# Last sums of two tiles by TensorE, and the last expert's up and down weights in two transfers each

## The diff under test

For tile 0, TensorE adds the rows of `xres` by products with the identity into the PSUM that holds the sums of experts 30 and 31, and the norm reads that PSUM. For tile 2, TensorE also adds the gathered rows, by products with a diagonal matrix of the gates (`sample_gate`), and the norm reads PSUM. Tile 1 keeps its order. Expert 31's up and down weights come in two transfers each; its products wait for the first half, and in their middle for the second. The last expert's products now stand behind TensorE's read of the count and inside the branch that it decides.

```diff
 def load(e, x, kind, half_in=None):
+    k = src.shape[1] if half_in is not None else 0
+    if half_in is not None:
+        sp.dma_start(expert_block(x, kind)[:, 0:k // 2, :], src[:, 0:k // 2, :]).then_inc(half_in, 16)
+    sp.dma_start(expert_block(x, kind)[:, k // 2:, :], src[:, k // 2:, :]).then_inc(e_in[(3 * x + kind) % SLOTS_W], 16)
-    sp.dma_start(expert_block(x, kind), src).then_inc(e_in[(3 * x + kind) % SLOTS_W], 16)
...
+def add_rows(t, opens):
+    for half in range(2):
+        for ps in [slice(0, 64), slice(64, 128)][0:ROWS[t] // 64]:
+            mm(last_sums[t][half][ps, :], ident[ps, ps], xres[ps, t, half * 512:(half + 1) * 512], start=opens, stop=False)
+
+def add_gated_sample(k):
+    pe.wait_ge(yg_in[2][k], 16)
+    for half in range(2):
+        last = mm(last_sums[2][half], sample_gate[k], ygat[0:NS_TOK, 2, k, half * 512:(half + 1) * 512], start=False, stop=k == 1)
+    return last
+
+def last_expert_alone():
+    base, x = NE - SLOTS_W, SLOTS_W - 1
+    pe.wait_ge(sample_gate_ready, 1)
+    add_rows(2, True)
+    product(base, x, 1, False, last_up_in)
+    last_rows(0, 0, True, False)
+    turn_act(NE - 1, 1)
+    last_rows(0, 1, True, False)
+    down(base, x, False, last_down_in)
+    last_rows(0, 2, False, False)
+    pe.wait_ge(summed, 2)
+    add_rows(0, False)
+    last_rows(1, 0, False, True).then_inc(xfin_ready[0], 1)
+    last_rows(1, 2, False, False).then_inc(sample_added, 1)
+    last_rows(1, 1, False, True).then_inc(last_added, 1)
+    pe.wait_ge(sample_added, 1)
+    add_gated_sample(0)
+    add_gated_sample(1).then_inc(xfin_ready[2], 1)
...
 experts(0)
 most = pe.value_load(cnti[0:1, 0:1], min_val=0, max_val=NTOK)
 with pe.If(most > SLOTS):
+    last_expert_of_round()
...
+with pe.Else():
+    last_expert_alone()
...
 sum_both(0)
 sum_both(1)
-add_last(0, xfin_ready)
-sum_both(2)
-add_last(1, xfin_ready)
-add_last(2, xfin_ready)
+dve.wait_ge(summed, 4)
+add_last(1, 1, xfin_ready[1])
 for t in range(TILES):
     final(t)
```

More of the change, by code:

```diff
@@ L280, in build @@
         pA = [ctx.enter_context(nc.psum_tensor(f"pA{b}", [P, 512], F32)) for b in range(2)]
-        pTr = [ctx.enter_context(nc.psum_tensor(f"pTr{b}", [P, 512], F32)) for b in range(2)]
+        pTr_both = ctx.enter_context(nc.psum_tensor("pTr", [P, 1024], F32))
+        pTr = [pTr_both[:, b * 512:(b + 1) * 512] for b in range(2)]
         pS = [ctx.enter_context(nc.psum_tensor(f"pS{b}", [P, 1024], F32)) for b in range(2)]
-        last_sums = [[pS[0][:, 0:512], pS[0][:, 512:1024]], [pTr[0][:, :], pTr[1][:, :]],
-                     [pA[0][0:NS_TOK, :], pA[1][0:NS_TOK, :]]]
+        last_sums = [[pS[0][:, 0:512], pS[0][:, 512:1024]], [pA[0][:, :], pA[1][:, :]],
+                     [pTr[0][0:NS_TOK, :], pTr[1][0:NS_TOK, :]]]
+        final_rows = [pS[0][:, :], xres[:, 1, :], pTr_both[0:NS_TOK, :]]
+        sample_gate = [pT[0:NS_TOK, k * NS_TOK:(k + 1) * NS_TOK] for k in range(2)]
         prompt_s = [pS[1][:, 0:512], pS[1][:, 512:1024]]
@@ L325, in build @@
         e_in = [sem(f"e_in{s}") for s in range(SLOTS_W)]
+        last_up_in = sem("last_up_in")
+        last_down_in = sem("last_down_in")
         pe_passed = sem("pe_passed")
@@ L403, in build @@
         summed = sem("summed")
-        xfin_ready = sem("xfin_ready")
+        xfin_ready = [sem(f"xfin_ready{t}") for t in range(TILES)]
+        sample_gate_ready = sem("sample_gate_ready")
+        sample_added = sem("sample_added")
         root_done = sem("root_done")
@@ L557, in _, with load @@
             sp.dma_start(brb[:, NG:], i["b_router2"][0].partition_broadcast(P)).then_inc(router_in, 16)
-            def load(e, x, kind):
+            def load(e, x, kind, half_in=None):
                 name = {GATE: "w_exp_gate", UP: "w_exp_up", DOWN: "w_exp_down"}[kind]
@@ L571, in load_gate, with load_down_before, load_up @@
                 load(e, x, GATE)
-            def load_down_before(n, e, x):
+            def load_down_before(n, e, x, half_in=None):
                 sp.wait_ge(up_read, n - 2)
-                load(e - 1, x - 1, DOWN)
-            def load_up(n, e, x):
+                load(e - 1, x - 1, DOWN, half_in)
+            def load_up(n, e, x, half_in=None):
                 sp.wait_ge(gate_read, n - 1)
-                load(e, x, UP)
+                load(e, x, UP, half_in)
             t_in(sp, "back", 1, TILES - 1)
@@ L605, in _ @@
                 load_up(e, e, e)
-            with sp.Fori(1, NE // SLOTS_W) as p:
+            with sp.Fori(1, NE // SLOTS_W - 1) as p:
                 for x in range(SLOTS_W):
@@ L610, in _ @@
                     load_up(p * SLOTS_W + x, p * SLOTS_W + x, x)
-            load_down_before(NE, NE, 0)
+            for e in range(NE - SLOTS_W, NE):
+                load_gate(e, e, e)
+                load_down_before(e, e, e)
+                load_up(e, e, e, last_up_in if e == NE - 1 else None)
+            load_down_before(NE, NE, NE, last_down_in)
             sp.wait_ge(slot_ready, 1)
@@ L1057, in _ @@
                 cs = slice(2 * n, 2 * n + 1)
-                act.wait_ge(xfin_ready, t + 1)
-                act.activation(oall[0:rows, t, :], xres[0:rows, t, :], ACT.Square, accum_out=ss[0:rows, cs]).then_inc(sq_done, 1)
+                act.wait_ge(xfin_ready[t], 1)
+                act.activation(oall[0:rows, t, :], final_rows[t], ACT.Square, accum_out=ss[0:rows, cs]).then_inc(sq_done, 1)
                 act.wait_ge(sq_done, n + 1)
@@ L1542, in transpose_rows, with product @@
                 last.then_inc(xt_ready, 1)
-            def product(base, i, x, picked=False):
+            def product(base, i, x, picked=False, half_in=None):
                 n, b = base + i, i % 2
@@ L1549, in product @@
                 kind = UP if x else GATE
-                pe.wait_ge(e_in[(3 * i + kind) % SLOTS_W], base * 6 + loads_of(i, kind))
+                if half_in is not None:
+                    pe.wait_ge(half_in, 16)
+                else:
+                    pe.wait_ge(e_in[(3 * i + kind) % SLOTS_W], base * 6 + loads_of(i, kind))
                 w = expert_block(i, kind)
                 for c in range(C):
+                    if half_in is not None and c == C // 2:
+                        pe.wait_ge(e_in[(3 * i + kind) % SLOTS_W], base * 6 + loads_of(i, kind))
                     if picked and c == C // 2:
@@ L1571, in turn_act, with down @@
                 last.then_inc(a_turned, 1)
-            def down(base, i, first=False):
+            def down(base, i, first=False, half_in=None):
                 n, b = base + i, i % 2
                 pe.wait_ge(at_ready, n + 1)
-                pe.wait_ge(e_in[(3 * i + DOWN) % SLOTS_W], base * 6 + loads_of(i, DOWN))
+                if half_in is not None:
+                    pe.wait_ge(half_in, 16)
+                else:
+                    pe.wait_ge(e_in[(3 * i + DOWN) % SLOTS_W], base * 6 + loads_of(i, DOWN))
                 if not first:
@@ L1581, in down @@
                 for f in range(FC):
+                    if half_in is not None and f == FC // 2:
+                        pe.wait_ge(e_in[(3 * i + DOWN) % SLOTS_W], base * 6 + loads_of(i, DOWN))
                     for half in range(2):
@@ L1606, in turn_last, with last_rows @@
                 last.then_inc(last_turned, 1)
-            def last_rows(e, t):
+            def last_rows(e, t, opens, closes):
                 pe.wait_ge(y_copied, NE - 1 + e)
@@ L1612, in last_rows, with last_expert_of_round @@
                     last = mm(last_sums[t][half], to_last[half * SLOTS:(half + 1) * SLOTS, e, OFF[t]:OFF[t] + ROWS[t]],
-                              ysb[half * SLOTS:(half + 1) * SLOTS, e, :], start=e == 0, stop=e == 1)
-                if e:
-                    last.then_inc(last_added, 1)
+                              ysb[half * SLOTS:(half + 1) * SLOTS, e, :], start=opens, stop=closes)
+                return last
[7 more added lines that the diff above has]
+                    last = mm(last_sums[2][half], sample_gate[k], ygat[0:NS_TOK, 2, k, half * 512:(half + 1) * 512], start=False, stop=k == 1)
+                return last
+            def last_expert_alone():
[16 more added lines that the diff above has]
+                add_gated_sample(1).then_inc(xfin_ready[2], 1)
+            def last_expert_of_round():
+                base, x = NE - SLOTS_W, SLOTS_W - 1
+                product(base, x, 1, False, last_up_in)
+                turn_act(NE - 1, 1)
+                down(base, x, False, last_down_in)
+                for t in range(TILES):
+                    last_rows(0, t, True, False)
+                    last_rows(1, t, False, True).then_inc(last_added, 1)
             def experts(r):
@@ L1632, in experts @@
                     base = NE - SLOTS_W
-                    for x in range(SLOTS_W):
+                    for x in range(SLOTS_W - 1):
                         expert(base, x, rows=x < SLOTS_W - 2)
[L1635 to L1641, removed]
+                    product(base, SLOTS_W - 1, 0)
```

(25 more changed lines are left out.)

## What the kernel has to compute

```python
eid = grp[:, None] * EXPERTS_PER_GROUP + top_i
gate = sum(one_hot(eid, N_EXPERTS) * (wg[:, None] * top_v)[..., None], axis=1)
y = zeros((B * S, Dm))
for e in range(N_EXPERTS):
    a = silu(x @ w_g[e]) * (x @ w_u[e])
    y = y + gate[:, e:e + 1] * (a @ w_d[e])
x = x + y
y_out = rmsnorm(x, g_final)
```

## The kernel as it stood

| what | value |
|---|---|
| time, median of 3 runs | 844.14 us (844.02 to 846.36) |
| the profiled execution's own time | 845.24 us |
| its span in the trace | 843.2 us |
| PE busy | 747.0 us (89%) |
| DVE busy | 198.2 us (24%) |
| DMA over the span | 309 GB/s |
| last product of PE ends | 829.95 us |
| last instruction of DVE ends | 839.84 us |

### Its profile

The page is one execution under the profiler, slowest core; times in us unless marked ns, Lnnn a source line. Parts: engine busy times, 40 slices in busy tenths (PEclk is TensorE's granted clock), DMA queues, the critical chain, the costliest instruction groups (busy, mean ns, idle before and its releaser), DMA issues.

```text
span 843.2 us, 12487 instructions
## 1 busy us (share of the span) xinstructions
PE 747.0 (89%) x5132; PEld 453.3 (54%) x5132; DVE 198.2 (24%) x513; ACT 121.7 (14%) x283; POOL 105.7 (13%) x195
## 2 busy tenths in 40 slices
PE   5999999999999999999999988878878888888983
PEld 3677665555854665655555545444545545445441
DVE  2002344236432063621111101101101101111117
ACT  3111221114212144010000000000000000000002
POOL 2110000100011001021211211111211112111020
PEclk9999999999999999899999999999999999999997
DMA  9964982250067424599999999999999999999993
GB/s 267 371 248 150 353 271 91 73 206 1 1 230 308 153 104 174 217 403 381 402 422 402 416 411 417 406 399 405 418 411 424 421 418 421 416 425 422 427 395 96
DMA packets 58591, 260.85 MB, mean 309 GB/s; under 512 B 13417, under 2 KB 29825, under 8 KB 45840
## 3 DMA queue, kind: packets, MB, share of 16 engines
q1 hardware_dynamic: 49904, 244.54, 74.0%
q0 software_dynamic: 7456, 15.60, 5.2%
q10 hardware_dynamic: 1184, 0.04, 0.1%
HBM read 248.24 MB, written 24.44 MB: 323 GB/s over the span
## 4 chain that ended last, share of the span: by engine, by line
PE 59%; DMA 34%; DVE 5%; issue 1%; ACT 0%; SPq 0%; POOL 0%; POOLq 0%; DVEq 0%
DMA ring<-in_w_exp_gate 22%; PE pA L1556 12%; PE pA L1107 12%; PE pA L1113 7%; PE pS L1583 7%; DMA ring<-in_w_exp_up 5%; DMA ahead<-in_w_exp_gate 4%; PE pA L1130 3%; PE pS L1570 2%; DMA ring<-y_d,slot 2%; DMA ring<-in_w_in 1%; PE pS L1196 1%; PE pA L1140 1%; PE pS L1175 1%; PE pA L1431 1%
## 5 line engine op out<-in xcount | busy, mean ns | idle before, releaser
L1556 PE MATMUL pA<-ring,zone 128*64 128x256 f32 x1536 | 179.1, 387 | 32.0 <-DMA ring<-in_w_exp_up 19.8
L1556 PEld LDWEIGHTS pA<-ring,zone 128*64 128x64 f32 x1536 | 114.7, 139 | 97.0 <-DMA ring<-in_w_exp_up 33.9
L1583 PE MATMUL pS<-ring,zone 128*64 128x512 f32 x384 | 89.4, 608 | 15.0 <-DVE zone L2042 13.5
L1107 PE MATMUL pA<-hT,ring 128*128 128x320 f32 x320 | 88.1, 434 | 1.6 <-DVE hT L1693 1.2
L2031 DVE TENSOR_TENSOR zone<-zone,pA 128x256 f32<-128x256 f32 x32 | 13.5, 421 | 277.8 <-ACT zone L1019 277.8
L1107 PEld LDWEIGHTS pA<-hT,ring 128*128 128x128 f32 x320 | 60.0, 190 | 26.0 <-DVE hT L1693 1.4
L1556 PE MATMUL pA<-ahead,zone 128*64 128x256 f32 x512 | 58.6, 381 | 11.0 <-DMA ahead<-in_w_exp_up 7.0
L1026 ACT ACTIVATE zone<-pS 128x512 f32<-128x512 f32 x32 | 19.1, 597 | 314.2 <-PE pS L1583 314.2
L1583 PEld LDWEIGHTS pS<-ring,zone 128*64 128x64 f32 x384 | 26.6, 138 | 60.0 <-issue 44.8
L1556 PEld LDWEIGHTS pA<-ahead,zone 128*64 128x64 f32 x512 | 37.8, 137 | 32.0 <-DMA ahead<-in_w_exp_up 11.4
L745 POOL COPY idx_cur<-srow 64x1 uint32 (+1 forms) x30 | 5.5, 182 | 307.8 <-PE pTr L1541 289.2
(11 more groups left out here) (306 smaller groups left out, 717.2 us busy)
## 6 DMA issues: line engine op xcount, KB each, us to landing
ring<-in_w_exp_gate SPq DMA_DIRECT2D x24, 2048.0 KB, 36.6
ring<-in_w_exp_up SPq DMA_DIRECT2D x24, 2048.0 KB, 36.4
ring<-in_w_exp_down SPq DMA_DIRECT2D x24, 2048.0 KB, 36.3
ahead<-in_w_exp_gate SPq DMA_DIRECT2D x8, 2048.0 KB, 33.8
ahead<-in_w_exp_up SPq DMA_DIRECT2D x8, 2048.0 KB, 37.6
ahead<-in_w_exp_down SPq DMA_DIRECT2D x8, 2048.0 KB, 36.8
ring<-in_w_in SPq DMA_DIRECT2D x6, 2048.0 KB, 14.1
y_d<-zeros SPq DMA_DIRECT2D x1, 8192.0 KB, 43.1
```

The costliest lines, as they stand in the source:

```text
L1107: last = mm(bank[:, 0:n], w[:, c, m * P:(m + 1) * P], xT[:, c, 0:n], start=c == 0, stop=c == C - 1)
L1556: last = mm(pA[b][half * SLOTS:(half + 1) * SLOTS, x * HF:(x + 1) * HF], xeT[:, b, c, :], w[:, c, half * HF:(half + 1) * HF], start=c == 0 ...
L1583: last = mm(pS[b][half * SLOTS:(half + 1) * SLOTS, 0:512], aT[:, b, f, :], w[:, f, half * 512:(half + 1) * 512], start=f == 0, stop=f == F ...
```

## Forecast, written ahead of the run

VectorE was taken to bound the end, from the gathered rows' landing at 828.04 us to 839.84 us; with ScalarE then setting the pace, it ends near 835.2 us, 4.6 us less, minus 0.6 us: 840.1 us, between 838.4 and 843.0 us.

## On the chip

The kernel now needs 0.71% more time.

The changed kernel took 851.45 us (median of 4 runs, 850.92 to 852.53) against 844.62 us for the kernel before in the same comparison: a ratio of 1.0071, 95% interval [1.0053, 1.0089]. By the ratio it is some 6 us slower, between the medians 6.8 us. The profiled execution has a span of 849.1 us against 843.2 us.

What follows compares the result with a forecast made beforehand.

Steps and rivals of the forecast that it cites:

- TensorE's read of the count and its branch ... may use that up: Before expert 31's up product: the read and branch may use up the about 1 us that the halved transfers save.
- 1 us that the halved transfers save: At expert 31's up product: halves shorten its 1.25 us wait for weights by about 1 us, off the gathers' path.
- 0.6 us was taken off the gain: Allowance for a product stall of 2 to 3 us, bringing tile 1's last sums about 1 us later than VectorE wants.
- a stall of 1.7 us: Products near expert 31's up product: 5.36 against 3.67 us, read as a stall of 1.7 us.
- The way to the other side: Jump over the rounds' code holds TensorE some 8 us, products end 7 us later, about 846 us; slower: chance 0.06.
- TensorE, idle there, does them.: After expert 31's products: TensorE takes tile 0's last sum, tile 2's gathered sums and its last sum from VectorE.
- the forecast gain of 4.6 us: From the gathered rows' landing, the last norm ends near 835.2 us instead of 839.84 us, 4.6 us less.
- The expected pace at the end: After about 830.7 us ScalarE sets the pace: square, read-out and root about 1.5 us each for tiles 1 and 2.
- the 5.0 us said: VectorE's work at the end: the sums that the prediction's terms take away from it, 5.0 us.

## Looking back

### Why the prediction failed

The forecast was 840.1 us, faster; measured were 851.45 us against 844.62, ratio 1.0071.

**The main cause.** The change put the last expert's products on the far side of a branch, behind the code of the rounds that isn't run. TensorE stood 3.34 us without work there, and then ran mostly at half clock (granted 0.60 and 0.52): the four products of `xres` and the last up product took 8.79 us to the start of the next product (817.17 to 825.96 us) instead of the 5.46 us that they take with no jump (815.16 to 820.62 us). With the two sides of the branch exchanged, so that these products stand right behind the comparison, gap and half clock were gone, and the kernel took as long as before (ratio 1.0001 [0.9988, 1.0014]). With the branch alone put into the kernel before, it took 849.07 us against 846.01 (ratio 1.0043 [1.0027, 1.0060]). That the half clock needs idle time and not a branch was shown with neither read nor branch: a wait of 3.06 us on VectorE in the same place gave a granted clock of 0.50, a last up product of 5.35 us and a ratio of 1.0064.

**The sum of what happened**, from the traces. Up to the product that follows the last down product, TensorE is 7.3 us late (833.26 against 825.95 us): 3.34 us gap, 3.33 us half clock (8.79 - 5.46), and 0.6 us for the new products in front of the up product (5.46 us with no jump, against 4.86 us of waiting and product before). From there to the end of the last norm it takes 12.46 instead of 13.89 us, a gain of 1.43 us. Together 5.9 us, the difference of the two spans (849.1 and 843.2 us).

**"TensorE's read of the count and its branch ... may use that up".** This is the step that failed first: read and branch were allowed to use up 1 us that the halved transfers save, and 0.6 us was taken off the gain. Gap and half clock took 6.7 us (3.34 + 3.33). The prediction read a product of 5.36 us in the kernel before, where 3.67 us is usual, as a stall of 1.7 us, and took that as the measure of a stall at the branch. It was not one: the granted clock there is 0.68, after TensorE had waited 1.99 us for weights. A look at the clock of that stretch would have shown that time without work can be paid for again in slow products behind it.

**The way to the other side.** As the strongest way to a slower kernel the prediction named a jump that holds TensorE for 8 us and makes its products 7 us late. The jump was the right cause, but the 7 us came out by luck: the jump took 3.3 us, and the clock, which the prediction did not have, supplied most of the rest. It had a chance of 0.06, though nothing in the rows read bore on the price of the jump.

That the gap is a fetch of instructions is supported, not proved. Both kernels with the jump have a packet of some 16 KB on the instruction queue inside the gap, 0.8 and 1.0 us after it begins; the kernels without the jump have none from 814 to 820 us, also not the one with a gap of 3.06 us. But the packet has passed some 2.5 us before the products start (by 814.7 against 817.17 us, and by 815.9 against 818.43 us), and what holds TensorE for that time stays open; the view doesn't say for which engine a packet is. The Trainium skill, "Runtime: NRT & Kernel Launch", section "Instruction fetch mechanics", says that a taken branch to code outside the loaded pages waits for a DMA fetch of the target. The traces fit that, with gaps of 3.34 and 3.60 us while the DMA engines were full (share 1.02 and 1.00), but don't show what the gap consists of.

**"TensorE, idle there, does them."** The sums moved off VectorE were given no time on TensorE. This step failed too: behind the last down product the forecast gain of 4.6 us shrank to 1.4 us. TensorE needs 9.5 us there, 4.0 us before the change, and tile 2's gathered rows are 3.6 us of it. With tile 0's rows and these gathered rows left out on TensorE, the end came 2.5 us earlier behind the down product (10.0 instead of 12.5 us): a gain of 3.9 us on the 13.9 us of the kernel before, near the forecast. The expected pace at the end, ScalarE's squares of tiles 1 and 2 back to back, holds with these sums left out and not with them.

**What held.** VectorE's work shrank by 4.6 us, near the 5.0 us said. Nothing shows a gain from the halved transfers: with the jump gone, the up product started right behind the products of `xres`, without waiting for weights, but these products take 1.9 us there, more than the 1.25 us that the up product waited for whole weights before. The halves were not undone alone.

### What to carry to other kernels

Put the code that an engine must run at once right behind a branch's comparison, or ahead of it, and the rare case on the far side: here that was worth some 6 us. Price a gap on TensorE by the work behind it as well: read the granted clock after the gaps that the kernel already has. Work moved to an idle engine still has a length, and where it follows the last input it is on the path.

### What the runs showed of the hardware

- A jump of TensorE over the code of the unused rounds took 3.34 and 3.60 us; read, compare and fall through showed no gap at all, and neither did the jump back of a loop (products at 573.69 and 574.33 us in the kernel before).
- After 3.06 to 3.60 us without work the granted clock fell to 0.50 to 0.60, with a branch as the cause of the gap and without one; after 1.2 us it stayed at 1.00. Waits of about 2 us went both ways: at the same place a product took 5.36 us after 1.99 us of waiting in the kernel before and 3.67 us after 2.09 us in the kernel after.
- Products of 64 rows each, on the two row halves in turn, took 1.13 us for four records; those on the lower half alone (tile 2's gathered rows) took 3.64 us for eight, which follow each other every 0.43 us, against about 0.27 us for the pairs. The Trainium skill, "TensorEngine Tiling (Array Packing)", section "Key Properties", says that tiles of the array work in parallel; this pair of numbers agrees.
- A semaphore raised by GpSimd's no-operation let TensorE pass at 817.05 us, before the records of two gathers that stand ahead of it (817.24 and 818.45 us); spans on GpSimd are rough in these profiles.
